# Expert batches placed in other stages of a decoder step: one instead of two in each mixer slot, more in each routing tile

## The diff under test

The mixer stage gets one batch in each slot in place of two (50 in all for 100). The table of batches for each tile is replaced by a rule: 38 where a tile's head steps and the top-k steps of the tile before it are spread together, 22 where only head steps are spread in the first routing stage, 34 where only head steps are spread in the second, and 24 for the last pass in place of 16. By tile, the first routing stage goes from 17, 28, 28 and 16 to 22, 38, 38 and 24; the second from 4 + 24, 28, 38, 38, 38 and 16 to 4 + 34, 38, 38, 38, 38 and 24. In all the first routing stage now holds 122 (it had 89), the mixer stage 50 (100), the second routing stage 214 (186) and the last 132 (143). The computation is the same.

```diff
@@ -489,7 +489,7 @@
-    order = mixer_order(range(U0, U1), GT, [("host", 0), ("host", 0)] if host else [])
+    order = mixer_order(range(U0, U1), GT, [("host", 0)] if host else [])
     GB, GBANKS = (1, 2) if host else (2, 4)
     batch = step0
@@ -1182,10 +1182,6 @@
-HEAD_BATCHES = (22, 17, 28, 28, 24, 28, 38, 38, 38)
-TAIL_BATCHES = 16
-
-
@@ -1212,7 +1208,7 @@
-        slots = HEAD_BATCHES[i] if heads else TAIL_BATCHES
+        slots = 38 if heads and tails else 22 if heads and T0 == 0 else 34 if heads else 24
         for a, b in zip(spread(heads, i, slots), spread(tails, i - 1, slots)):
             order += a + b
             if batch is not None:
```

## The computation

```python
# mixers: o_a (GLA), o_b (dilated attention), both from z = h @ w_in
merged = jax.nn.sigmoid(gza) * (o_a @ w_branch_a) + jax.nn.sigmoid(gzb) * (o_b @ w_branch_b)
x = x + g1 * (merged @ w_out)
h2 = rms_norm(x, norm2_g) * (1 + sc2) + sh2
# peer_ffn(h2): e = indices (token, 8 heads, 16), gate = softmax of their scores
a = jax.nn.gelu(jnp.einsum('td,thkd->thk', hb, u[eb], preferred_element_type=jnp.float32))
return jnp.einsum('thk,thkd->td', (gb * a).astype(v.dtype), v[eb])
```

## Where the time went without the edit

| | |
|---|---|
| time, median of 3 runs | 5014.84 us (5012.66 to 5022.62) |
| time of the profiled execution | 5014.84 us |
| its span | 5012.9 us |
| PE busy | 3557.4 us (71%) |
| DVE busy | 2386.3 us (48%) |
| ACT busy | 888.3 us (18%) |
| POOL busy | 1157.4 us (23%) |
| DMA moved | 1554.79 MB, mean 310 GB/s |
| granted PE clock, mean | 0.84 |

### Its profile

How to read it: one execution, slowest core, us unless ns; L and a number is a source line. 1 busy time by engine, 2 the same in 40 slices (tenths; PEclk the granted TensorE clock), 3 DMA queues, 4 the chain that set the end, 5 groups by cost and what they waited for, 6 DMA issues and landing times. The chain is left out here.

```text
span 5012.9 us, 47048 instructions
## 1 busy us (share of the span) xinstructions
PE 3557.4 (71%) x16009; PEld 1480.1 (30%) x16009; DVE 2386.3 (48%) x7008; ACT 888.3 (18%) x2460; POOL 1157.4 (23%) x1041
## 2 busy tenths in 40 slices
PE   6999999999567647666567665666676665565555
PEld 1444444444343312222233322222222211111111
DVE  1100000000346166679566665477677678566665
ACT  0100000000340102112233322112211211111111
POOL 0000000000000023233333343233333333444443
PEclk9899999999785879888687787888888878677777
DMA  8053254536434669999899999999999999899998
GB/s 299 31 180 131 81 178 149 179 129 226 157 115 169 227 277 403 410 414 387 336 361 372 376 412 388 401 413 414 415 397 406 402 401 387 364 420 421 420 421 337
DMA packets 350148, 1554.79 MB, mean 310 GB/s; under 512 B 29803, under 2 KB 103019, under 8 KB 213956
## 3 DMA queue, kind: packets, MB, share of 16 engines
q0 software_dynamic: 149184, 1082.52, 52.8%
q1 hardware_dynamic: 175238, 421.02, 23.5%
q10 hardware_dynamic: 25520, 48.68, 2.5%
HBM read 1473.65 MB, written 170.19 MB: 328 GB/s over the span
## 5 line engine op out<-in xcount | busy, mean ns | idle before, releaser
L1382 PE MATMUL ex_acc<-ex_UV,ex_diag 64*64 64x512 f32 x8192 | 1304.8, 767 | 987.6 <-ACT ex_diag L1348 987.1
L1263 POOL DMA_INDIRECT ex_UV<-in_peer_uv,expert_idx x1024 | 1146.3, 1119 | 2513.2 <-PE ex_acc L1382 1868.2
L1311 DVE CUSTOM_DVE_ANT_0 ex_UV<-ex_UV,ex_h 128x1024 f32<-128x1024 f32 x1024 | 1240.4, 1223 | 723.7 <-DMA ex_UV<-in_peer_uv,expert_idx 722.9
L402 PE MATMUL z_ps<-win,hT 128*128 128x464 f32 x2688 | 1056.3, 555 | 21.5 <-ACT z_stage L374 11.5
L1382 PEld LDWEIGHTS ex_acc<-ex_UV,ex_diag 64*64 64x64 f32 x8192 | 359.7, 161 | 1823.4 <-issue 1802.4
L402 PEld LDWEIGHTS z_ps<-win,hT 128*128 128x128 f32 x2688 | 511.1, 191 | 556.4 <-issue 536.3
L815 DVE TENSOR_TENSOR mx_x<-mx_G,mx_ab 128x512 f32<-128x512 f32 x8 | 5.5, 690 | 1137.2 <-PE mx_G L652 1137.0
L1352 ACT ACTIVATE ex_u<-ex_u 128x2 f32<-128x2 f32 x512 | 103.9, 203 | 1681.6 <-DVE ex_u L1317 1664.0
L1348 ACT ACTIVATE ex_diag<-ex_eye,ex_w 128x64 f32<-128x64 f32 x1024 | 300.3, 341 | 538.3 <-DVE ex_w L1304 537.5
L1524 PE MATMUL rt_G<-rt_w,rt_Tg 128*128 128x512 f32 (+1 forms) x536 | 270.8, 652 | 72.4 <-DMA rt_w<-in_w_out 59.6
L542 POOL DMA_DIRECT2D mx_masks<-table_masks x2 | 1.3, 643 | 1287.6 <-POOLq L139 1287.6
(11 more groups left out here) (338 smaller groups left out, 2586.7 us busy)
## 6 DMA issues: line engine op xcount, KB each, us to landing
out_kv_w_sample<-in_cache_kv_w SPq DMA_DIRECT2D x8, 8188.0 KB, 42.2
win<-in_w_in SPq DMA_DIRECT2D x21, 1856.0 KB, 11.4
z_scratch<-z_stage ACTq DMA_DIRECT2D x21, 1856.0 KB
rt_w<-in_w_out SPq DMA_DIRECT2D x34, 1024.0 KB, 25.2
rt_w<-in_peer_wq SPq DMA_DIRECT2D x33, 1024.0 KB, 22.9
rt_w<-in_w_branch_a SPq DMA_DIRECT2D x32, 1024.0 KB, 17.4
ada<-in_ada_w SPq DMA_DIRECT2D x12, 2048.0 KB, 8.2
mx_z<-z_scratch SPq DMA_DIRECT2D x72, 256.0 KB, 7.3
```

Of the source, the lines that this page charges most:

```text
L402: last = nc.tensor.matmul(pz[t % NBK][:, 0:W], hT[:, c, t * P:(t + 1) * P], w[u][:, c, :], start=(c == 0), stop=(c == KD - 1))
L1263: pool.indirect_dma_start(out=self.UV[n % RING][:, :], out_offset=None, in_=self.k.i["peer_uv"], in_offset=bass.IndirectOffsetOnAxis(ap=se ...
L1311: nc.vector.tensor_tensor_reduce(out=self.U[r], in0=self.U[r], in1=self.h2[i % 2][:, :], scale=1.0, scalar=0.0, op0=ALU.mult, op1=ALU.add, ...
L1382: last = self.nc.tensor.matmul(self.acc[half][c:c + 64, :], self.dg[rows, r, :], self.V[r][rows, b * 512:(b + 1) * 512], start=(j == 0), s ...
```

## A guess before measuring

The prediction took the chip as DMA-bound from about 1800 us on, so that DMA idle time decides. It summed -220 + 308 - 56 - 20 = +12 us to 5027 us, between 4980 and 5060 us.

## Measured

Run time went up by 1.1%.

The changed kernel takes 5077.34 us (median of 4 runs, 5075.43 to 5079.75) against 5018.73 us for the kernel before (4 runs, 5012.66 to 5029.77): a ratio of 1.0114, 95% interval 1.0095 to 1.0135. The profiled execution took 5078.2 us, its span is 5076.1 us.

A forecast was written before the change was run, and what follows sets the result against it.

The forecast's parts named there:

- +308 us for the batches in the routing stages: Both routing stages, at about 99% DMA share: 61 added batches cost their full 5.05 us each, +308 us.
- -56 us in the last: Last stage: 11 fewer batches at 5.05 us each give back 56 us.
- -20 us for better spread top-k steps: Two routing tails, VectorE 90% busy: 24 batches in place of 16 spread the top-k work, some 10 us less each.
- The direction: Whole kernel: slower by over 0.2%, given a chance of 0.50; faster by over 0.2% was given 0.32.
- the mixer stage's term: Second mixer stage: halving its 100 batches takes it from 650 to about 430 us, a saving of 220 us.
- The mixers' own chain: Second mixer stage: after the change it follows the mixers' PE, ACT and DVE steps, not DMA; alone that chain took 235 us.
- its 430 us: Second mixer stage: the time forecast to be left there after the change, about 430 us.
- 95 us were forecast: Second mixer stage: DMA idle time grows from about 60 to 95 us.
- The rival of the prediction: Second mixer stage: TensorE reaches the mixers' products sooner, waits inside their chain shrink; stage 385 us, kernel about 4982 us.

## Looking back

### Why the prediction was wrong

The change took one of two expert batches out of each slot of the second mixer stage (100 to 50) and placed the 50 in the routing stages (61 more) and the last stage (11 fewer). The prediction was 5027 us, from -220 us in the mixer stage, +308 us for the batches in the routing stages, -56 us in the last and -20 us for better spread top-k steps. The direction, to which it gave a chance of 0.50, was right; the size was not. 5077 us were measured, outside the range of 4980 to 5060 us.

**The main cause of the measured slowdown.** The 50 batches saved only 181 us in the mixer stage, 3.6 us each, and cost 4.8 to 5.1 us each where they went. The stage didn't get shorter by more because TensorE still waited for a batch's fresh diagonal (the scaled matrix that it multiplies the gathered rows with) in nearly every slot: 182 us of such waits with two batches in each slot, 128 us with one. When TensorE alone did each batch's products one slot later, with no work changed, this wait fell to 29 us, VectorE's waits for TensorE in the mixers' steps from 159 to 64 us, the stage from 479 to 406 us and the program from 5077 to 5006 us, 0.29% below the kernel before (ratio 0.9971, 0.9957 to 0.9984). That turns the slowdown into a small gain.

**How the wait comes about.** Each engine works through the common list in order. In a slot VectorE scales the weights of the last batch, ScalarE makes the diagonals from them, and TensorE does sixteen matmuls (2.6 us on average) before it comes to the mixers' next product, on which VectorE's next mixer step depends. So TensorE can't start a batch's products before VectorE has come to the same slot. In one slot of the changed kernel VectorE was done with its batch at 2787.64 us and stood idle until 2792.51 us, since the scores had started behind those matmuls, at 2789.64 us. Of that slot 1.07 us are TensorE's wait for the diagonal and 3.69 us the matmuls. The Trainium skill, in "PSUM — Partial Sum Buffer", section "Engine vs sequencer instructions", says that the queues of ScalarE and VectorE are strictly first in, first out and that matmuls start and complete in program order; the timeline agrees for TensorE, the scores (2789.64 us) begin as the batch's products end (2789.70 us, a modelled end).

**The slot has a price of its own.** With the 50 batches in pairs behind every second slot, the wait in the slots fell to 83 us, the stage to 434 us and the time to 5027 us. Per slot the waits are 3.6 us (two batches in each of 50 slots), 2.6 us (one in each of 50) and 3.3 us (two in each of 25); per batch they are 1.8, 2.6 and 1.7 us. Taken as so much for each slot and so much for each batch, the three give an estimate of 1.5 to 1.8 us for a slot and 0.8 to 1.1 us for a batch. The change halved the batches and kept the slots.

**The step that failed: the mixer stage's term.** It counted the saving on VectorE: 160 us of batch work, 50 us of waits for gathers and 10 us of waits on the GELU chain go, and VectorE's waits for TensorE in the mixers' steps stay as they are. The three terms together came out right: VectorE's busy time fell by 145 us (401 to 256), its waits for gathers by 62 us (71.5 to 9.2) and those on the GELU chain by 14 us (15.5 to 1.6), 222 us in all. What failed is the change in the waits for TensorE, which the sum put at nothing: in five groups of mixer steps they grew by 50 us, from 109 to 159 us (scores 29 to 44, states 63 to 76, `mx_k` 10 to 22, `mx_attm` 3 to 10, `mx_E` 4 to 8). The rest, 9 us more saved, are smaller waits and the stage's ends. So the saving was 181 us and not 220: 39 of the 51 us by which the sum missed. The batches' work was also taken too large, 3.2 us a batch for 2.9, and the gather waits too small; that these two nearly cancel is luck. Two runs show that time taken off VectorE alone doesn't shorten the stage: with half of each dot product left out, VectorE was busy 55 us less, its waits for TensorE grew by 41 us and the stage lost 10 us; with TensorE's products a slot later as well, the half dot products took nothing more off (407 us against 406).

On TensorE the stages read as follows (busy and idle time add up to the stage; the waits for a diagonal are those in the slots, without the one of 9 to 17 us that three of the windows hold at their end):

| mixer stage | stage us | TensorE busy | idle | of it waiting for a diagonal in the slots | DMA share |
|---|---|---|---|---|---|
| before: 100 batches, two in a slot | 660 | 424 | 236 | 182 | 0.94 |
| changed: 50, one in a slot | 479 | 302 | 177 | 128 | 0.80 |
| 50, pairs at every second slot | 434 | 288 | 146 | 83 | 0.86 |
| 50, products a slot later | 406 | 294 | 112 | 29 | 0.90 |
| none | 262 | 185 | 77 | 0 | 0.41 |

Against the empty stage, the 50 batches of the changed kernel add 117 us of TensorE's work and 100 us of its idle time. From before to after, TensorE's busy time fell by 122 us (2.4 us a batch) and its idle time by 59 us, 54 of them in waits for a diagonal.

**The mixers' own chain.** The prediction took it as 235 us, from the first mixers; without batches this stage took 262 us. The units are as many but do more here: all 12 of VectorE's reductions of the scores read 1024 columns, where in the first mixers 9 of 12 read 512, and TensorE is busy 185 us against 145. That isn't the miss: the prediction didn't build its 430 us on it. It saw that the stage would follow this chain and not the DMA, and that was right: the DMA share fell to 0.80, and the DMA idled about 139 us there, where 95 us were forecast.

**The routing and last stages.** The 61 batches placed in the routing stages cost 295 us (159 + 136), where 288 us were forecast (+308 at 5.05 us a batch, less 20 us for the spread top-k steps); no run measured these two parts singly. The last stage gave back the 56 us of the forecast. Placing the batches in the routing stages rather than behind everything did help: the kernel with only the mixer stage changed took 5106 us, and by stages the routing numbers are worth about 18 us. The last 5 us are a later start of the first batches, in stages that the change doesn't touch, and within what executions differ by there.

**The rival of the prediction.** It said that with one batch a slot TensorE would reach the mixers' products sooner and the stage would end at 385 us. It named the right engine but not its condition: TensorE reaches them sooner only if it need not wait for the diagonal. Where that was arranged, the stage took 406 us and the program came out faster.

**Still open:** whether the kernel before, with two batches in each slot and 182 us of such waits, gains as much or more from products a slot later, since that was not tried and the 0.29% may be the shift's alone; and what limits the stage once the products come a slot later: the wait for diagonals fell by 99 us there and TensorE's busy time by 9 us, but the rest of its idle time grew from 49 to 83 us. The stage with half of the columns left out of TensorE's products doesn't say what those products cost, as the clock fell with them (see below).

### What to carry to other kernels

When work of a second kind is woven into a chain in fixed slots, count for each slot what the chain's next instruction must wait for on each in-order engine, including the handoffs between engines, and not only the busy time of the engine that looks fullest. If a wait is paid for each slot, taking half of the work out of every slot leaves part of it (here 128 of 182 us); fewer slots with more work in them make it smaller (83 us), and the dependent part issued a slot later removes most of it (29 us). A batch moved from a stage where it costs 3.6 us to one that is bound by DMA, where it costs 4.8 to 5.1 us, loses time even if no work is added.

### What the runs showed of the hardware

With the batches' products cut from 512 to 256 columns in the mixer stage, the granted clock of TensorE fell from 0.80 to 0.69 there (1 stands for 2.4 GHz, 0.5 for 1.2 GHz), although its busy share was nearly the same (302 of 479 us, 293 of 474 us). This is one execution, but the clock was lower in each part of the stage (0.67 to 0.71 against 0.75 to 0.83), and it was 0.79 to 0.82 in this stage in five other executions with 50 batches. The untouched score products took 522 ns in place of 426 ns on average, and 50 us less of batch products left TensorE only 9 us less busy. So in this stage leaving out work didn't show what the work costs, and the clock had to be read beside it.
